# A two-layer decoder on one core: the delta-rule inverse's transpose by 32x32 turns on VectorE, its last merge on one quarter, a gather split without GpSimd, and another order of the expert loads

## The diff under test

- Delta rule, levels 1 to 4: the update of Z by TensorE and its addition by VectorE are gone. Z is T with every 32x32 block turned in place by VectorE's transpose, which is the whole transpose as long as T's blocks are at most 32 wide. Level 5 keeps both updates.
- Level 6: only the 64x64 quarter that is not zero is computed, in "half" (64 columns, from `LTm` directly, so that level's mask is gone), in ScalarE's copy (with a minus sign) and in "full".
- Router: GpSimd's two multiplies and two subtractions of the low part are gone. VectorE makes the high part of token tile 0 ahead of the router and two low parts inside it, each in one operation; ScalarE makes the high part of tile 1 only.
- The first expert of a layer reads its rows from `xs` directly, tile by tile as they are written, and not from GpSimd's window.
- The down weights of an expert pair are loaded after the gate and up weights of the next pair.
- Some semaphores are merged.

```diff
@@ -397,22 +397,27 @@
-    def load_pair(layer, q, third, gu_used, d_used):
+    def load_pair_gu(layer, q, third, gu_used):
...
+    def load_pair_d(layer, q, third, d_used):
...
-        load_pair(layer, 3, 0, NE * layer + 1, NE * layer + 2)
+        load_pair_gu(layer, 3, 0, NE * layer + 1)
...
                 before = i * 12 + (NE * layer + 2 * (j - RING_PAIRS))
-                load_pair(layer, i * 6 + j, j % RING_PAIRS, before + 1, before + 2)
+                load_pair_gu(layer, i * 6 + j, j % RING_PAIRS, before + 1)
+                load_pair_d(layer, i * 6 + (j - 1), (j - 1) % RING_PAIRS, before)
+        load_pair_d(layer, PAIRS - 1, (PAIRS - 1) % RING_PAIRS, NE * layer + 2 * (PAIRS - RING_PAIRS))
@@ -481,7 +486,8 @@
             for g in range(2):
-                load_pair(1, g, g, NE - 1, NE)
+                load_pair_gu(1, g, g, NE - 1)
+                load_pair_d(1, g, g, NE)
@@ -563,18 +569,7 @@
-        n = 1 + 3 * layer
-        pool.wait_ge(sem("norm_rstd"), 2 * n + 2)
         pool.wait_ge(sem("logits_done"), layer + 1)
-        for c in range(TT):
-            pool.wait_ge(sem("xh_gather"), TT * layer + c + 1)
-            whole = region[:, D * c:D * c + D].rearrange("p (k q) -> p k q", k=KT)
-            link(pool.tensor_scalar(whole, h[:, c, :].rearrange("p (q k) -> p k q", k=KT),
-                                    rstd[:, c:c + 1], None, ALU.mult))
-            pool.tensor_tensor(xl_part[:, c], whole, xh_part[:, c].bitcast(F32), ALU.subtract
-                               ).then_inc(sem("xl_gather"), 1)
-        pool.wait_ge(sem("xl_gather"), TT * layer + 2)
@@ -589,6 +584,8 @@
         for e in range(RING):
+            if e == 2:
+                pool.wait_ge(sem("xe_ready"), NE * layer + 1)
@@ -708,8 +705,13 @@
             act.wait_ge(sem("half_done"), n + 1)
-            act.activation(Xm.rearrange("p u n -> p (u n)"), bank[4][:, :], ACT.Copy
-                           ).then_inc(sem("X_ready"), 1)
+            if level < 6:
+                act.activation(Xm.rearrange("p u n -> p (u n)"), bank[4][:, :], ACT.Copy
+                               ).then_inc(sem("X_ready"), 1)
+            else:
+                act.activation(Xm[64:128, :, 0:64],
+                               bank[4][64:128, :].rearrange("p (u n) -> p u n", u=4)[:, :, 0:64], ACT.Copy,
+                               scale=-1.0).then_inc(sem("X_ready"), 1)
@@ -782,11 +784,10 @@
         act.wait_ge(sem("norm_rstd"), 2 * n + 2)
-        for c in range(TT):
-            act.activation(xh_part[:, c], h[:, c, :].rearrange("p (q k) -> p k q", k=KT), ACT.Copy,
-                           scale=rstd[:, c:c + 1]).then_inc(sem("xh_gather"), 1)
-        act.wait_ge(sem("group_shift"), layer + 1)
-        act.activation(rt[:, 2, :, 0:NG], rt[:, 1, :, 0:NG], ACT.Exp).then_inc(sem("group_exp"), 1)
+        act.activation(xh_part[:, 1], h[:, 1, :].rearrange("p (q k) -> p k q", k=KT), ACT.Copy,
+                       scale=rstd[:, 1:2]).then_inc(sem("high_act"), 1)
+        act.wait_ge(sem("route_dve"), 2 * layer + 1)
+        act.activation(rt[:, 2, :, 0:NG], rt[:, 1, :, 0:NG], ACT.Exp).then_inc(sem("route_act"), 1)
@@ -1006,12 +1007,18 @@
         elif name == "half":
-            pe.wait_ge(sem("LM_ready"), n)
+            if level < 6:
+                pe.wait_ge(sem("LM_ready"), 5 * pair + level)
...
             for u in range(4):
-                ins = pe.matmul(bank[4][:, P * u:P * u + P], LMm[:, u, :], Tm[:, u, :], start=True, stop=True)
+                if level < 6:
+                    ins = pe.matmul(bank[4][:, P * u:P * u + P], LMm[:, u, :], Tm[:, u, :],
+                                    start=True, stop=True)
+                else:
+                    ins = pe.matmul(bank[4][64:128, P * u:P * u + 64], LTm[0:64, u, 64:128],
+                                    Tm[0:64, u, 0:64], start=True, stop=True)
@@ -1023,9 +1030,16 @@
                 ins.then_inc(sem("fullT_done"), 1)
-            for u in range(4):
-                ins = pe.matmul(bank[6][:, P * u:P * u + P], Xm[:, u, :], Zm[:, u, :], start=True, stop=True)
-            ins.then_inc(sem("fullZ_done"), 1)
+            if level == 5:
+                for u in range(4):
+                    ins = pe.matmul(bank[6][:, P * u:P * u + P], Xm[:, u, :], Zm[:, u, :],
+                                    start=True, stop=True)
+                ins.then_inc(sem("fullZ_done"), 1)
+            if level == 6:
+                for u in range(4):
+                    ins = pe.matmul(bank[6][0:64, P * u:P * u + 64], Xm[64:128, u, 0:64],
+                                    Zm[64:128, u, 64:128], start=True, stop=True)
+                ins.then_inc(sem("fullZ_done"), 1)
@@ -1239,21 +1254,23 @@
             gather(k, 1).then_inc(sem("gather_done"), 1)
-        pe.wait_ge(sem("xs_act"), 4 * layer + 4)
-        pe.wait_ge(sem("xs_dve"), 4 * layer + 4)
-        def gate_up(x, g, e1, fills, used):
+        def gate_up(x, g, e1, fills, used, direct=False):
...
             pe.wait_ge(sem(f"expert_gu{s}"), fills * 32)
-            pe.wait_ge(sem("xe_ready"), e1)
+            if not direct:
+                pe.wait_ge(sem("xe_ready"), e1)
...
             for k in range(KT):
+                if direct:
+                    pe.wait_ge(sem("xs_act" if k % 2 == 0 else "xs_dve"), 4 * layer + k // 2 + 1)
+                rows = xs[:, k, 0:CAP] if direct else xe[:, x, k, :]
                 for a in range(2):
-                    ins = pe.matmul(bank[4 + x][64 * a:64 * a + 64, 0:FE], xe[:, x, k, :], w[:, a, k, :],
+                    ins = pe.matmul(bank[4 + x][64 * a:64 * a + 64, 0:FE], rows, w[:, a, k, :],
@@ -1315,7 +1332,7 @@
             q, g = q0 + b, b % RING_PAIRS
-            gate_up(0, g, 2 * q + 1, fill(b), 2 * q - 1 if q else None)
+            gate_up(0, g, 2 * q + 1, fill(b), 2 * q - 1 if q else None, direct=(b == 0))
@@ -1525,7 +1542,7 @@
             ins.then_inc(sem("B0_ready"), 1)
-        elif name == "half" and level < 6:
+        elif name == "half" and level < 5:
@@ -1537,10 +1554,19 @@
                                   ).then_inc(sem("T_ready"), 1)
-            dve.wait_ge(sem("fullZ_done"), n)
             dve.wait_ge(sem("Z_ready"), pair * 7 + level)
-            dve.tensor_tensor(Zm.rearrange(flat), bank[6][:, :], Zm.rearrange(flat), ALU.add
-                              ).then_inc(sem("Z_ready"), 1)
+            if level < 5:
+                dve.wait_ge(sem("T_ready"), n + 1)
+                dve.transpose(Zm.rearrange(flat), Tm.rearrange(flat)).then_inc(sem("Z_ready"), 1)
+            elif level == 5:
+                dve.wait_ge(sem("fullZ_done"), 2 * pair + 1)
+                dve.tensor_tensor(Zm.rearrange(flat), bank[6][:, :], Zm.rearrange(flat), ALU.add
+                                  ).then_inc(sem("Z_ready"), 1)
+            else:
+                dve.wait_ge(sem("fullZ_done"), 2 * pair + 2)
+                corner = bank[6][0:64, :].rearrange("p (u n) -> p u n", u=4)[:, :, 0:64]
+                dve.tensor_tensor(Zm[0:64, :, 64:128], corner, Zm[0:64, :, 64:128], ALU.add
+                                  ).then_inc(sem("Z_ready"), 1)
@@ -1633,7 +1659,18 @@
+        def low_part(c, high_sem, high):
+            dve.wait_ge(high_sem, high)
+            dve.scalar_tensor_tensor(out=xl_part[:, c], in0=h[:, c, :].rearrange("p (q k) -> p k q", k=KT),
+                                     scalar=rstd[:, c:c + 1], in1=xh_part[:, c].bitcast(F32), op0=ALU.mult,
+                                     op1=ALU.subtract).then_inc(sem("xl_gather"), 1)
+        dve.tensor_scalar(xh_part[:, 0], h[:, 0, :].rearrange("p (q k) -> p k q", k=KT), rstd[:, 0:1], None,
+                          ALU.mult).then_inc(sem("high_dve"), 1)
         dve.wait_ge(sem("logits_done"), layer + 1)
+        low_part(0, sem("high_dve"), layer + 1)
@@ -1690,9 +1727,10 @@
         ins.then_inc(sem("picked"), 1)
-        dve.tensor_tensor(diff, m2, m1, ALU.subtract).then_inc(sem("pair_diff"), 1)
-        dve.wait_ge(sem("offsets_done"), layer + 1)
+        dve.tensor_tensor(diff, m2, m1, ALU.subtract).then_inc(sem("route_dve"), 1)
+        low_part(1, sem("high_act"), layer + 1)
+        dve.wait_ge(sem("offsets_done"), 2 * layer + 1)
```

More of the change, by code:

```diff
@@ L640, in _ @@
             d = [decay[:, i, :] for i in range(10)]
-            act.wait_ge(sem("ab_abs"), 1)
+            act.wait_ge(sem("decay_dve"), 1)
             link(act.activation(d[1], d[1], ACT.Exp, scale=-1.0))
@@ L644, in _ @@
             link(act.activation(d[4][:, 0:NH], ab_row[:, 0, :], ACT.Exp))
-            act.activation(d[2], d[2], ACT.Exp, scale=-1.0).then_inc(sem("ab_exp"), 1)
+            act.activation(d[2], d[2], ACT.Exp, scale=-1.0).then_inc(sem("decay_act"), 1)
             for name, pair, level in plan:
@@ L661, in _ @@
                 elif name == "cum":
-                    act.wait_ge(sem("cum_ready"), 1)
+                    act.wait_ge(sem("decay_dve"), 3)
                     link(act.activation(d[6], d[5], ACT.Exp))
```

(31 more changed lines are left out.)

## The program it belongs to

```python
def chunk_gated_delta_rule(q, k, v, g, beta):
    ...
    lmat = jnp.where(strict, jnp.einsum("bhncd,bhnsd->bhncs", k_beta, k) * decay, 0.0)
    eye = jnp.broadcast_to(jnp.eye(c, dtype=jnp.float32), lmat.shape)
    tmat = lax.linalg.triangular_solve(eye + lmat, eye, left_side=True, lower=True, unit_diagonal=True)
    u = jnp.einsum("bhncs,bhnse->bhnce", tmat, v_beta)
    ...

def hierarchical_moe(xn, w_group, b_group, w_expert, b_expert, w_gate, w_up, w_down):
    ...
    gprob = jax.nn.softmax((xf @ w_group + b_group).astype(jnp.float32), axis=-1)
    gp, gidx = lax.top_k(gprob, 1)
    ...
    ev, eidx = lax.top_k(elog_sel, MOE_TOP_K)
    ew = jax.nn.softmax(ev, axis=-1) * gp
    ...
        hg = jnp.einsum("td,edf->tef", xf, w_gate[gi])
        hu = jnp.einsum("td,edf->tef", xf, w_up[gi])
        hh = jax.nn.silu(hg) * hu * cw[:, :, None]
        y = y + jnp.einsum("tef,efd->td", hh, w_down[gi])
    return y.reshape(b_, s_, d_)
```

## Where the time went without the edit

| | before |
|---|---|
| median of 3 runs | 1008.09 us (1005.51 to 1009.28) |
| profiled execution | 1005.88 us, span 1004.2 us |
| TensorE busy | 935.8 us (93% of the span) |
| VectorE busy | 367.8 us (37%) |
| ScalarE busy | 267.2 us (27%) |
| GpSimd busy | 105.2 us (10%) |
| mean granted TensorE clock | 0.974 |
| HBM read | 245.92 MB |
| the chain that ended last | TensorE 83%, VectorE 8%, ScalarE 5%, GpSimd 1%, DMA 1% |

### One profiled run, no edit

One profiled execution on the slowest core, in us unless ns is written; L12 is line 12 of the kernel. 1 busy time (PEld: TensorE's weight loads), 2 busy tenths in 40 slices (PEclk: granted clock), 3 DMA queues, 4 the chain that ended last, 5 costly groups with the idle time before them and its releaser, 6 DMA issues.

```text
span 1004.2 us, 14204 instructions
## 1 busy us (share of the span) xinstructions
PE 935.8 (93%) x5297; PEld 602.5 (60%) x5297; DVE 367.8 (37%) x855; ACT 267.2 (27%) x533; POOL 105.2 (10%) x165
## 2 busy tenths in 40 slices
PE   5999898998978999999998979999889999999986
PEld 5887787766545555555554458864565555555542
DVE  2474747336255222222223220442722222222233
ACT  2233333322142221222212134551322122221221
POOL 5000000000042000000000000220510000000000
PEclk9999999999997999999999989999799999999999
DMA  9805200322093899999999864100368999999901
GB/s 301 320 24 169 84 1 1 136 85 84 1 371 132 316 421 420 420 421 421 422 421 366 323 238 166 55 1 31 137 251 336 422 421 420 422 422 422 394 27 42
DMA packets 60133, 247.70 MB, mean 247 GB/s; under 512 B 10704, under 2 KB 19632, under 8 KB 35376
## 3 DMA queue, kind: packets, MB, share of 16 engines
q1 hardware_dynamic: 60080, 246.98, 61.9%
HBM read 245.92 MB, written 1.05 MB: 246 GB/s over the span
## 4 chain that ended last, share of the span: by engine, by line
PE 83%; DVE 8%; ACT 5%; issue 2%; POOL 1%; DMA 1%; POOLq 0%; DVEq 0%; ACTq 0%
PE bank L1256 23%; PE bank L1283 11%; PE bank L909 10%; PE bank L1294 7%; PE bank L939 6%; PE bank L1162 3%; PE bank L1078 2%; PE bank L952 2%; PE bank L1014 2%; PE bank L1027 2%; PE bank L1023 2%; PE bank L1268 2%; PE bank L1226 2%; PE bank L882 1%; PE bank L1265 1%
## 5 line engine op out<-in xcount | busy, mean ns | idle before, releaser
L1256 PE MATMUL bank<-moe_w,scr 128*64 128x256 f32 x1408 | 163.1, 386 | 5.2 <-POOL scr L589 5.2
L1256 PEld LDWEIGHTS bank<-moe_w,scr 128*64 128x64 f32 x1408 | 103.8, 139 | 68.0 <-issue 25.1
L939 PE MATMUL bank<-xT,wring 128*128 128x256 f32 x384 | 94.1, 388 | 0.0
L1762 DVE SCALAR_TENSOR_TENSOR xh_part<-bank,row_w,xh_part 128x512 fp32r<-128x512 f32 x64 | 48.1, 751 | 111.4 <-PE bank L1294 68.7
L1283 PE MATMUL bank<-moe_w,scr 128*64 128x512 f32 x352 | 84.3, 599 | 4.5 <-DVE xh_part L1762 3.2
L909 PE MATMUL bank<-wring,xT 128*128 128x512 f32 x192 | 84.6, 602 | 0.0
L810 ACT ACTIVATE scr<-bank 64x256 f32<-64x256 f32 x64 | 24.0, 375 | 219.0 <-PE bank L1256 219.0
L589 POOL COPY scr<-region 128x512 f32 x64 | 39.4, 615 | 393.0 <-PE bank L1256 363.9
L1294 PE MATMUL bank<-xh_part 128*128 128x512 f32 x256 | 77.3, 424 | 2.3 <-DVE xh_part L1762 2.3
L827 ACT ACTIVATE xh_part<-bank,row_w 128x512 fp32r<-128x512 f32 x64 | 44.0, 688 | 121.9 <-PE bank L1283 63.8
L939 PEld LDWEIGHTS bank<-xT,wring 128*128 128x128 f32 x384 | 71.0, 196 | 8.2 <-issue 0.2
(11 more groups left out here) (270 smaller groups left out, 1207.1 us busy)
## 6 DMA issues: line engine op xcount, KB each, us to landing
moe_w<-in_moe_w_gate_dram SPq DMA_DIRECT2D x44, 1024.0 KB, 15.8
moe_w<-in_moe_w_up_dram SPq DMA_DIRECT2D x44, 1024.0 KB, 17.9
moe_w<-in_moe_w_down_dram SPq DMA_DIRECT2D x44, 1024.0 KB, 13.1
wring<-in_moe_w_gate_dram SPq DMA_DIRECT2D x20, 1024.0 KB, 17.2
wring<-in_moe_w_up_dram SPq DMA_DIRECT2D x20, 1024.0 KB, 19.2
xT<-in_moe_w_down_dram SPq DMA_DIRECT2D x10, 1024.0 KB, 11.6
wring<-in_moe_w_down_dram SPq DMA_DIRECT2D x10, 1024.0 KB, 13.7
wring<-in_gdn_w_in_dram SPq DMA_DIRECT2D x8, 1024.0 KB, 12.9
```

The costliest lines, as they stand in the source:

```text
L939: ins = pe.matmul(bank[j % 2][:, 0:T], chunk(source)[:, k, col:col + P], xT[:, k, :], start=(k == 0), stop=(k == KT - 1))
L1256: ins = pe.matmul(bank[4 + x][64 * a:64 * a + 64, 0:FE], xe[:, x, k, :], w[:, a, k, :], start=(k == 0), stop=(k == KT - 1), skip_group_che ...
L1762: dve.scalar_tensor_tensor(out=y_low, in0=bank[7][:, :], scalar=row_w[:, x:x + 1], in1=y_high[:, a, :].bitcast(F32), op0=ALU.mult, op1=ALU ...
```

## Measured

New time over old: 0.9764, so faster.

The kernel after takes 983.58 us (median of 4 runs, 982.27 to 984.86) against 1007.27 us before: 23.7 us less, a ratio of 0.9764 with a 95% interval of 0.974 to 0.9788. The profiled execution took 984.86 us, with a span of 983.2 us, 21.0 us less than the one before. TensorE is busy for 920.0 us (before 935.8), GpSimd for 80.7 us (before 105.2), and the mean granted TensorE clock is 0.978 (before 0.974).

What follows compares the result with a forecast made beforehand. The prediction took TensorE to bound the delta rule and VectorE's chain the router. Savings of 11.5 us (delta rule), 12.5 us (routers) and 2 us (first experts) sum to 26 us: 1008 - 26 = 982 us, between 973 and 993 us.

Steps and rivals of the forecast that it cites:

- the delta rule: Delta rule: Z updates leaving TensorE at levels 1 to 4 and a smaller level 6 save 11.5 us together.
- the routers: Both layers' routers: VectorE's chain without GpSimd's work beside it, less the new low parts, saves 12.5 us.
- the first experts: First expert of each layer: no wait of 2.6 us for GpSimd's window, 1 us a layer kept, 2 us.
- the second expert's window is still needed, so 1 us a layer: First expert of each layer: of the 2.6 us wait for GpSimd's window, only 1 us is saved.
- the price of the low parts on VectorE: Router: VectorE's new low parts cost 1.4 us each, the second mostly inside a wait, so minus 1.7 us.
- the further 1 us that was forecast for the clock: Router: 1 us more saved because TensorE idles less and its clock falls less.
- only 0.2 us of the 0.89 us a level would come back: Delta rule, first three pairs, levels 1 to 4: 10.7 us removed, 0.2 us a level lost, about 8 us stay.
- the last pair would gain 0.5 us: Delta rule, last pair: T's addition takes the place of the Z update on the path, 0.5 us saved in all.
- the quarter at level 6: Delta rule, level 6: two groups of 0.89 us and their copies are halved, about 0.8 us a pair, 3 us.
- The rival with the slow turn: Delta rule: a 4 us turn holds up each of 16 "full" by 2.5 us, 1022 us; slower had chance 0.03.
- The order of the loads: Loads of the experts' weights: the new order gives nothing, since TensorE shows no wait for weights.

## Looking back

### Why the prediction was right in its sum and wrong in its terms

The forecast was 982 us, 26 us less; the measurement was 983.58 us, 23.7 us less. The sum is right by luck: its three terms were 11.5 us for the delta rule, 12.5 us for the routers and 2 us for the first experts, and the parts tried alone measured 2.8, 9.2 and 10.8 us.

**The main cause.** The gain comes from two kinds of TensorE wait that became shorter or went: for VectorE's chain in the routers, which ran faster without GpSimd's work beside it, and for GpSimd's window ahead of each layer's first expert, together with the stretch at half clock behind that wait. In the traces of the two kernels, 21.0 us apart, the two routers are 10.2 us shorter, the stretches from the gather to the first expert 6.3 us, the expert phases 3.0 us, and everything up to the first router, with the delta rule, 1.4 us. Alone, the direct read of the first expert's rows made the kernel 10.8 us faster (ratio 0.9893), the router without GpSimd's low part 9.2 us (0.9909), and the whole delta-rule part 2.8 us (0.9972). The product of the three ratios is 0.9775, and the whole change measured 0.9764 (0.974 to 0.9788).

**The first expert: forecast 2 us, alone 10.8 us.** The step that failed is "the second expert's window is still needed, so 1 us a layer". In effect it took the first expert for too short: its matmuls last 3.5 us, and GpSimd had both windows ready at 320.08 us, before the second expert's start at 320.34 us, so the whole wait of 2.6 us a layer went. And it left out what the wait did to the clock. After the idle stretch TensorE ran at 0.51 and 0.64 of its clock for 4 us, and with eleven useless matmuls in the wait the first expert ran at 1.00. These alone made the kernel 5.6 us faster, and shortened each expert phase by 1.65 us, as the direct read does. In the trace of the direct read the two stretches from the gather to the first expert are 6.1 us shorter and the expert phases 3.3 us; some 3 us more lie in the second mixer and at the end (155.46 to 153.56 us and 42.27 to 41.16 us). The mixer was nearly as short with the delta-rule part alone, with the router's part alone and with no low part (153.74 to 153.85 us), and none of these touches it, and in the trace of the whole change neither stretch is shorter (155.36 and 42.28 us), so by the traces those 3 us do not belong to the direct read; what moves them is open. The Trainium skill, "TensorE: Matmul & The Clock Gate", section "Why this matters for your kernels", advises against long idle gaps of TensorE between bursts of matmuls, since they bring it back to the lower clock. The experiment with the useless matmuls agrees in kind: the first expert began at 0.51 without them and at 1.00 with them. It shows it for a gap of 2.65 us, shorter than those that the page speaks of.

**The router: forecast 12.5 us, alone 9.2 us.** The mechanism was right: the four operations of 1.3 to 2.5 us fell to 0.17, 0.24, 0.24 and 0.42 us, and with GpSimd's four operations left out altogether, and no low part anywhere, the kernel was 16.6 us faster (ratio 0.9835). The term that was mis-sized is the price of the low parts on VectorE. They were put at 1.4 us each, the second mostly hidden in a wait, 1.7 us in all; they take 2.07 and 1.99 us. In the first router of the whole change, VectorE's chain up to the choice of experts is 5.0 us shorter: the stretched operations gave back 7.0 us, and the first low part took 2.0 us of them. From there to the gather it was 4.54 us before, 4.45 us after the change and 3.2 us with no low part anywhere. Before the change TensorE's clock was 0.50 to 0.55 there, and 1.00 without low parts, so the further 1 us that was forecast for the clock can be had, but the second low part takes it: it holds up the positions of the tokens, while TensorE's offsets had been ready for some 1.4 us, and the wait that was to hide it lasts only 0.65 us without it. So each router is 5.1 us shorter and not 6.2 us. The rate was taken from an addition that reads its operands in order. An operation of the low part's own kind that reads in order takes 0.75 us for 128x512, while this one reads `h` with a step of eight elements and takes 2.07 us for twice the size; whether the step is the reason was not measured.

**The delta rule: forecast 11.5 us, alone 2.8 us.** Three steps failed.

- That only 0.2 us of the 0.89 us a level would come back, so that 8 us stay in the first three pairs. In the trace of the whole change these pairs, from the start of level 1 to that of level 5, are 6.1 us shorter. The Z update had been covering T's addition. With it gone, TensorE waits for the addition eight times, for 6.8 us in all and up to 1.0 us each, and in those levels nothing is saved. A level of the third pair with no such wait fell from 4.57 to 3.85 us, and one with it stayed at 4.80 us.
- That the last pair would gain 0.5 us: its level takes 3.85 us before and after, since TensorE's wait for the addition (0.88 us) takes the whole place of the update.
- That the rest of a pair would be shorter too, by 3 us for the quarter at level 6, with nothing put down for the clock. From the start of level 5 to the next pair's level 1 the first two pairs took 33.5 and 33.1 us before and 36.0 and 35.7 us after, 5.1 us longer together. TensorE's clock, 1.00 throughout before, falls behind its wait at level 5, and behind its wait for the next pair's L. With the delta-rule part alone it was 0.66 from 90 to 100 us and from 145 to 150 us; with the turns alone and whole matrices at level 6 it stayed at 1.00 in both, and that kernel was 5.2 us faster by the ratio (0.9948, 0.9934 to 0.9962), with the quarter only 2.8 us (0.996 to 0.9985). The waits at level 5 were there before, without a fall; what is new is less work for TensorE around them. In the second pair of the whole change this eats all that was gained: TensorE starts level 6 earlier than before by 2.6 us, runs at 0.56 of its clock from 145 to 150 us, and starts that pair's next update of the state at 154.67 us instead of 154.69 us.

**The rival with the slow turn** did not happen: a turn of 128x512 takes 0.71 us, about as long as the addition of the same size (0.69 us), as was assumed, and nobody waits for it.

**The order of the loads**, forecast at nothing, was not tried alone. The product of the other three leaves 0.1% for it, but each of the three ratios is known to 0.1 to 0.3% only, so a gain or a loss of some 4 us would not show.

### What to carry to other kernels

Price a wait of TensorE as the wait and the half-clock stretch that may follow it: here 2.6 us of idling cost 1.65 us more. Not every such wait costs that: in the delta rule before the change waits of 2.6 and 2.1 us left the clock at 1.00, and behind waits as long it fell once work around them was taken away. So look at the granted clock behind a wait again after taking matmuls away, and before counting a matmul as saved, ask which engine's step it covered. On a critical chain, compare small VectorE operations that run beside GpSimd's work with the same ones that do not: 0.23 us became 2.14 us. And price a new operation from a row of its own kind and access pattern, or give it a wide range.

### What the runs showed of the hardware that was not expected

- Useless work made the kernel faster: eleven 128x128 float32 matmuls in a wait of 2.6 us, once a layer, gave 5.6 us (ratio 0.9944, 0.9931 to 0.9958). The clock behind the waits accounts for 3.3 us of them.
- Fewer and smaller matmuls made it slower, or at best no faster: with quarter-size groups at level 6 and the turns the ratio to the kernel before was 0.9972, with whole groups and the turns 0.9948. The two intervals overlap a little.
- A VectorE operation on 128x64 that takes 0.23 us took 2.14 us beside a GpSimd subtraction of 2.34 us and ended within 0.1 us of it. Beside a GpSimd multiply of 3.8 to 3.9 us the stretched operation ended 2.14 to 2.16 us after the multiply's start, and later ones were not stretched.
